# Block 2 on one core: the tile in front of a large norm is computed for x first, then for the context

### What does this kernel compute?

```python
def ffn_half_step(s, m, i, norm_g, w_in, w_out):
    h = modulate(rmsnorm(s, norm_g), m, i)
    gu = h @ w_in
    y = (jax.nn.silu(gu[..., :D_FF]) * gu[..., D_FF:]) @ w_out
    return s + 0.5 * gate(m, i) * y
...
    for l in range(DEPTH):
...
        xs = ffn_half_step(xs, m_x, 0, ffn1_norm[l], ffn1_w_in[l], ffn1_w_out[l])
        cs = ffn_half_step(cs, m_c, 0, ffn1_norm[l], ffn1_w_in[l], ffn1_w_out[l])

        hx = modulate(rmsnorm(xs, mix_norm[l]), m_x, 1)
        hc = modulate(rmsnorm(cs, mix_norm[l]), m_c, 1)
        px = hx @ w_in[l]
...
        xs = xs + gate(m_x, 1) * mix_x
        xs = ffn_half_step(xs, m_x, 2, ffn2_norm[l], ffn2_w_in[l], ffn2_w_out[l])
        if not last:
...
            cs = cs + gate(m_c, 1) * mix_c
            cs = ffn_half_step(cs, m_c, 2, ffn2_norm[l], ffn2_w_in[l], ffn2_w_out[l])
    return rmsnorm(xs, final_norm)
```

### What does the change do?

Two-stream norms behind a product (the four named above) are marked `two`. The tile in front of them is computed by `parted`: its matmuls 256 columns wide, all of x and then all of the context, in two banks; the statistic of x is taken after the first five chunks' matmuls of the context. ScalarE and VectorE norm the 8 chunks of x, with the context's last residual update and square after the first two, then the 8 chunks of the context. TensorE takes the statistic of the context after the modulation units, and then the next phase's first two units for x (the second lagging six chunks) and after that for the context, each product 256 columns wide.

```diff
@@ -729,9 +732,13 @@
         def norm_mod(l, i, nseg):
-            return norm_x(nseg, None, h2_hi, h2_lo,
+            spec = norm_x(nseg, None, h2_hi, h2_lo,
                           bias=lambda c, s: mods[:, l, 3 * i * DC + c, s:s + 1],
-                          gain_of=lambda c, s: mod_gs[:, l, i, c, s:s + 1], split=l == DEPTH - 1 and i == 1)
+                          gain_of=lambda c, s: mod_gs[:, l, i, c, s:s + 1])
+            if nseg == 2 and (l, i) != (0, 0):
+                spec["two"] = [dict(chunks=[[(resid(c, s), s * SEQ, SEQ)] for c in range(DC)], off=s * SEQ, width=SEQ,
+                                    bank=(stat, op_)[s], scale=spec["scale"], jobs=spec["jobs"][s::2]) for s in range(2)]
+            return spec
         sg_conv = u1[:, :, 0:SEQ]
...
@@ -922,14 +933,42 @@
                     n("sum", 1)
                 n("norm", 1)
-            def unit(name, j, i, hi, lo, width, weights, c0=0, ring=2):
+            def norm_half(spec):
+                cols = slice(spec["off"], spec["off"] + SEQ)
+                if spec["off"] == 0:
+                    pe.wait_ge(s_sum, n("sum", DC - 1))
+                    n("sq", 2 * (DC - 1))
+                    pe.wait_ge(s_flat, n("norm"))
+                    pe.wait_ge(s_modout, n("mod"))
+                pe.matmul(spec["bank"][:, cols], ones, rstd[:, cols], start=True, stop=False)
+                pe.wait_ge(s_sq, n("sq", 1))
+                pe.matmul(spec["bank"][:, cols], ones, sq[:, n("sum") % 2, cols], start=False, stop=True).then_inc(s_sum, 1)
+                n("sum", 1)
+                n("norm", 1)
+            def parted(t, bank, other, weights, hi, lo, nk, spec):
+                for seg in range(2):
+                    cols = slice(seg * SEQ, (seg + 1) * SEQ)
+                    for k in range(nk):
+                        if seg and k == STAT_BEHIND:
+                            norm_half(spec["two"][0])
+                        wh, wl = weights(whi, k), weights(wlo, k)
+                        to = (bank, other)[seg][:, cols]
+                        pe.matmul(to, wh, hi[:, k, cols], start=(k == 0), stop=False)
+                        pe.matmul(to, wh, lo[:, k, cols], start=False, stop=False)
+                        ins = pe.matmul(to, wl, hi[:, k, cols], start=False, stop=(k == nk - 1))
+                    ins.then_inc((s_accx, s_acc)[seg], 1)
...
@@ -963,9 +1002,11 @@
                     for e, k in ((0, step), (1, step - lag)):
                         if not 0 <= k < DC:
                             continue
-                        if ph.s0 + e == 0 and k == 0:
+                        if e and k == 0:
+                            pe.wait_ge(s_lohalf, n("lohalf", 1))
+                        elif ph.s0 + e == 0 and k == 0:
                             pe.wait_ge(s_head_lo, 1)
-                        elif k == (4 if ph.s0 + e == 0 else 0):
+                        elif k == (4 if e or ph.s0 == 0 else 0):
                             pe.wait_ge(s_lo, ph.s0 + e + 1)
                         for m in range(2):
                             bank = bank_of(ph, e, m, 4)[:, 0:width]
@@ -974,10 +1015,24 @@
                             pe.matmul(bank, wh, hi[:, k, 0:width], start=(k == 0), stop=False)
                             pe.matmul(bank, wh, lo[:, k, 0:width], start=False, stop=False)
                             ins = pe.matmul(bank, wl, hi[:, k, 0:width], start=False, stop=(k == DC - 1))
-                            if k == DC - 1:
+                            if k == DC - 1 and not ctx_behind:
                                 ins.then_inc(s_acc, 1)
-            def down(name, hi, lo, width, c0, alo0):
+                if ctx_behind:
+                    for e in range(2):
+                        for k in range(DC):
+                            if e == 0:
+                                pe.wait_ge(s_hl, n("hl", 1))
+                            for m in range(2):
+                                bank = bank_of(ph, e, m, 4)[:, SEQ:2 * SEQ]
+                                cols = slice(k * 256 + m * P, k * 256 + m * P + P)
+                                wh, wl = (w[:, (ph.s0 + e) % 2, cols] for w in (whi, wlo))
+                                pe.matmul(bank, wh, hi[:, k, SEQ:2 * SEQ], start=(k == 0), stop=False)
+                                pe.matmul(bank, wh, lo[:, k, SEQ:2 * SEQ], start=False, stop=False)
+                                ins = pe.matmul(bank, wl, hi[:, k, SEQ:2 * SEQ], start=False, stop=(k == DC - 1))
+                                if k == DC - 1:
+                                    ins.then_inc(s_acc, 1)
+            def down(name, hi, lo, width, c0, alo0, spec=None):
                 ph = by_name[name]
...
                     pe.wait_ge(s_accfree, ph.t0 - 2 if j < 2 else ph.t0 if j < 4 else t - 3)
+                    if spec and j == DC - 1:
+                        pe.wait_ge(s_accfree, t - 2)
+                        parted(t, down_bank(ph, j), ctx_bank(ph), lambda w, k: w[:, s % 2, k * P:(k + 1) * P], hi, lo, FH, spec)
+                        continue
                     bank = down_bank(ph, j)[:, 0:width]
                     for k in range(FH):
                         if j == 0:
@@ -1298,23 +1357,29 @@
                 nm = f"2.{l}."
                 last = l == DEPTH - 1
-                def ffn(name, nseg, norm_spec):
-                    norm(norm_spec)
+                def ffn(name, nseg, norm_spec, after=None):
+                    two = norm_spec.get("two")
+                    if not two:
+                        norm(norm_spec)
                     if ("gap", name + ".up0") in SITES:
                         gap_mods(name + ".up0")
-                    first_units(name + ".up0", h2_hi, h2_lo, nseg * SEQ, nseg)
+                    if two:
+                        norm_half(two[1])
+                        first_units(name + ".up0", h2_hi, h2_lo, SEQ, 1, ctx_behind=True)
+                    else:
+                        first_units(name + ".up0", h2_hi, h2_lo, nseg * SEQ, nseg)
                     for h in range(2):
                         for j, i in steps(pe, FH, 2):
                             if h == 0 and i is None and j < 2:
                                 continue
                             unit(f"{name}.up{h}", j, i, h2_hi, h2_lo, nseg * SEQ, plain(256), ring=4)
-                        down(f"{name}.down{h}", a2_hi, a2_lo, nseg * SEQ, 0, n("alo", FH) - FH)
-                ffn(nm + "ffn1", 2, norm_mod(l, 0, 2))
-                norm(norm_mod(l, 1, 2))
+                        down(f"{name}.down{h}", a2_hi, a2_lo, nseg * SEQ, 0, n("alo", FH) - FH, after if h else None)
+                ffn(nm + "ffn1", 2, norm_mod(l, 0, 2), norm_mod(l, 1, 2))
                 gap_mods(nm + "in")
+                norm_half(norm_mod(l, 1, 2)["two"][1])
                 T = SEQ if last else 512
-                first_units(nm + "in", h2_hi, h2_lo, T, 1 if last else 2)
+                first_units(nm + "in", h2_hi, h2_lo, SEQ, 1, ctx_behind=not last)
                 for j in range(2, 4):
                     unit(nm + "in", j, None, h2_hi, h2_lo, T, plain(256), ring=4)
                 pe.wait_ge(s_accfree, by_name[nm + "q01"].t0)
@@ -1408,9 +1473,16 @@
                 n("job", len(pairs))
                 pe.wait_ge(s_olo, n("job"))
                 pe.wait_ge(s_c2lo, c2_done(l))
-                for j, i in steps(pe, 4):
-                    unit(nm + "out", j, i, h2_hi, h2_lo, T, plain(256))
-                ffn(nm + "ffn2", 1 if last else 2, norm_mod(l, 2, 1 if last else 2))
+                for j in range(4):
+                    unit(nm + "out", j, None, h2_hi, h2_lo, T, plain(256), upto=1 if j == 3 and not last else None)
+                spec = norm_mod(l, 2, 1 if last else 2)
+                if not last:
+                    ph = by_name[nm + "out"]
+                    t, s = ph.t0 + DC - 1, ph.s0 + 3
+                    pe.wait_ge(s_accfree, t - 1)
+                    parted(t, bank_of(ph, 3, 1), ctx_bank(ph), lambda w, k: w[:, s % 2, k * 256 + P:(k + 1) * 256],
+                           h2_hi, h2_lo, DC, spec)
+                ffn(nm + "ffn2", 1 if last else 2, spec, None if last else norm_mod(l + 1, 0, 2))
...
+            def round_two(spec, ph, between=None):
+                first, second = spec["two"]
+                def among_x(e):
+                    if e == 2:
+                        round_second(ph, 0)
+                        act.wait_ge(s_accfree, ph.t0)
+                        square(second, DC - 1)
+                    if e == DC - 1:
+                        take_root(second)
+                round_norm(first, among_x)
+                round_second(ph, 1)
+                round_norm(second, between)
...
@@ -2006,22 +2103,23 @@
             def flatten(spec):
-                w_ = spec["width"]
+                w_, off = spec["width"], spec.get("off", 0)
                 if len(spec["chunks"]) < DC:
                     n("chunk", len(spec["chunks"]))
```

(114 more changed lines are left out.)

### Where does the old version spend its time?

The page is one execution under the profiler, slowest core; times in us unless marked ns, Lnnn a source line. Parts: engine busy times, 40 slices in busy tenths (PEclk is TensorE's granted clock), DMA queues, the critical chain, the costliest instruction groups (busy, mean ns, idle before and its releaser), DMA issues.

```text
span 2660.0 us, 47402 instructions
## 1 busy us (share of the span) xinstructions
PE 2570.2 (97%) x19893; PEld 2245.7 (84%) x19893; DVE 1482.8 (56%) x2153; ACT 1028.5 (39%) x1404; POOL 55.3 (2%) x76
## 2 busy tenths in 40 slices
PE   7999999999999999999999999999999999998999
PEld 6999899899899888888776778888788888866999
DVE  6877786777877643334535453333543333546655
ACT  4545564545466431222334432222322222344433
POOL 2003000000100000000000000000000000000000
PEclk9999999999999999999999999999999999999999
DMA  8577766657685652432536442332442433554573
GB/s 233 166 236 184 224 173 191 207 191 220 192 225 165 184 141 75 123 85 81 158 93 195 143 129 75 107 106 70 123 124 74 122 85 97 167 156 140 149 203 108
DMA packets 613845, 393.61 MB, mean 148 GB/s; under 512 B 47470, under 2 KB 609428, under 8 KB 613539
## 3 DMA queue, kind: packets, MB, share of 16 engines
q1 hardware_dynamic: 610623, 383.31, 49.9%
q0 software_dynamic: 2176, 6.42, 1.1%
q10 hardware_dynamic: 868, 1.31, 0.2%
HBM read 389.94 MB, written 1.05 MB: 147 GB/s over the span
## 4 chain that ended last, share of the span: by engine, by line
PE 88%; DVE 5%; ACT 2%; issue 1%; DMA 1%; DVEq 1%; POOL 1%; SPq 0%; ACTq 0%
PE acc L950 12%; PE acc L951 12%; PE acc L952 12%; PE scores L950 6%; PE scores L951 6%; PE scores L952 6%; PE scores L993 3%; PE scores L994 3%; PE scores L995 3%; PE acc L993 3%; PE acc L994 3%; PE acc L995 3%; PE stat L1120 1%; DVE hf L2051 1%; DVE wlo L1971 1%
## 5 line engine op out<-in xcount | busy, mean ns | idle before, releaser
L1450 ACT ACTIVATE whi<-raw 128x2048 fp32r<-128x2048 f32 (+3 forms) x346 | 568.9, 1647 | 845.3 <-PE acc L952 252.6
L1971 DVE TENSOR_TENSOR wlo<-raw,whi 128x2048 fp32r<-128x2048 f32 (+2 forms) x306 | 629.0, 2056 | 228.9 <-ACT whi L1450 228.4
L950 PE MATMUL acc<-h_hi,whi 128*128 128x256 f32 (+1 forms) x2052 | 661.5, 322 | 11.7 <-DVE u L2517 3.5
L951 PE MATMUL acc<-h_lo,whi 128*128 128x256 f32 (+1 forms) x2052 | 653.0, 318 | 0.0
L952 PE MATMUL acc<-h_hi,wlo 128*128 128x256 f32 (+1 forms) x2052 | 652.8, 318 | 0.0
L950 PEld LDWEIGHTS acc<-h_hi,whi 128*128 128x128 f32 x2052 | 388.8, 189 | 49.2 <-issue 9.5
L951 PEld LDWEIGHTS acc<-h_lo,whi 128*128 128x128 f32 x2052 | 388.9, 190 | 28.5 <-issue 1.2
L952 PEld LDWEIGHTS acc<-h_hi,wlo 128*128 128x128 f32 x2052 | 388.6, 189 | 27.5
L950 PE MATMUL scores<-h_hi,whi 128*128 128x256 f32 (+1 forms) x960 | 319.8, 333 | 1.9 <-DVE wlo L1971 1.7
L951 PE MATMUL scores<-h_lo,whi 128*128 128x256 f32 (+1 forms) x960 | 318.0, 331 | 0.0
L952 PE MATMUL scores<-h_hi,wlo 128*128 128x256 f32 (+1 forms) x960 | 317.9, 331 | 0.0
(11 more groups left out here) (306 smaller groups left out, 3474.9 us busy)
## 6 DMA issues: line engine op xcount, KB each, us to landing
raw<-in_ffn_w_in_dram SPq DMA_DIRECT2D x176, 512.0 KB, 5.1
raw<-in_w_mod_dram SPq DMA_DIRECT2D x72, 1024.0 KB, 5.1
raw<-in_w_in_dram SPq DMA_DIRECT2D x62, 1024.0 KB, 5.8
raw<-in_w_up_dram SPq DMA_DIRECT2D x88, 512.0 KB, 5.2
raw<-in_ffn_w_out_dram SPq DMA_DIRECT2D x64, 704.0 KB, 4.6
raw<-in_w_down_dram SPq DMA_DIRECT2D x32, 704.0 KB, 4.6
raw<-in_w_out_dram SPq DMA_DIRECT2D x16, 1024.0 KB, 6.0
raw<-in_w_branch_dram SPq DMA_DIRECT2D x16, 512.0 KB, 6.3
```

Of the source, the lines that this page charges most:

```text
L950: pe.matmul(bank, wh, hi[:, c0 + k, 0:width], start=(k == 0), stop=False)
L951: pe.matmul(bank, wh, lo[:, c0 + k, 0:width], start=False, stop=False)
L1450: return act.activation(out_, in_, ACT.Copy, **kw)
L1971: dve.tensor_tensor(wlo[:, s % 2, 0:el], raw[:, slot, 0:el], f32(whi[:, s % 2, 0:el]), ALU.subtract).then_inc(s_lo, 1)
```

### How fast was the old version?

| what | before |
|---|---|
| time, median of three | 2659.37 us |
| the profiled execution | 2661.77 us, its span 2660.0 us |
| granted TensorE clock, mean | 0.995 |
| TensorE busy | 2570.2 us (97%) |
| VectorE busy | 1482.8 us (56%) |
| ScalarE busy | 1028.5 us (39%) |
| TensorE busy, 1287 to 1309 us (in front of `2.0.in`) | 19.24 of 22 us, clock 0.92 |
| TensorE busy, 1541 to 1563 us (in front of `2.0.ffn2`) | 17.45 of 22 us, clock 1.00 |
| TensorE busy, 1910 to 1932 us (in front of `2.1.ffn1`) | 17.43 of 22 us, clock 1.00 |
| TensorE busy, 2280 to 2302 us (in front of `2.1.in`) | 18.78 of 22 us, clock 1.00 |
| one low half of a weight unit on VectorE (128x1024), 1551.56 us | 1.22 us |
| one stat matmul call, 128x256 columns and 128x512 columns | 0.38 us and 0.59 us |
| modulation matmuls in the gap at 1546.67 us | 2.89 us |
| chain that ended last | PE 88%, DVE 5%, ACT 2% |

### What was predicted before the run?

TensorE was taken to bound the kernel except around block 2's four two-stream norms. Gains of 3 to 3.8 us at three and about 2.5 us at `2.0.ffn2` make 12 us, less residue 11 us: 2648 us, range 2642 to 2655 us.

### Faster or slower?

New time over old: 0.9978, so close to no change.

Timed side by side, the kernel before took 2659.75 us and the changed kernel 2652.89 us (medians of nine runs each); the ratio is 0.9978, with a 95% interval of 0.9970 to 0.9987. It is faster, by about 6 us by the ratio (the medians differ by 6.9 us), where 11 us were forecast.

The account below looks back on a forecast made before the run.

Parts of the forecast that it names:

- What TensorE loses at a norm: In front of `2.0.ffn2`, some 5.6 us are lost between last tile and gapless running; the change leaves about 1 us.
- The transposes: At the four two-stream norms of block 2, the change was said to halve them; no separate time given.
- That x's products cover the context's norm: At the changed norms, x's 96 narrow products (11.4 us) were to cover most of the context's norm.
- The strongest way to the other side: At the norms: context's first chunk 5 us after x's products, narrow pairs add 5 us, 2665 us; slower: chance 0.05.
- The price of narrow matmuls: At each changed norm, two at 0.12 us replace one at 0.23 us: about 0.01 us per pair, 1.3 us per norm.
- The gains per norm: At the four two-stream norms: net 3 to 3.8 us for three, about 2.5 us in front of `2.0.ffn2`.
- The term for `2.1.in`: In front of the last layer's `in` product: a net gain of 3 to 3.8 us, as for two other norms.

### Why was the prediction right in direction and mis-sized?

**The main cause of the outcome.** The change pays at three of its four norms and not at the fourth, in front of `2.1.in`, the last layer's `in` product. At the three, the traces give 3.7, 2.6 and 2.9 us less (in front of `2.0.in`, `2.0.ffn2` and `2.1.ffn1`). At the fourth, TensorE finishes the first units (the products of the next phase's first two blocks of weights) 3.5 us earlier and then stands still for 5.9 us, because the third unit's weights were loaded late: the second weight unit's second half, whose rounding frees the raw buffer, is now rounded by VectorE behind x's eight normed chunks. With that half put back inside x's norm at this one place, the wait was gone and the kernel took 2648.5 us against 2661.7 us for the kernel before (ratio 0.9948, 0.9934 to 0.9961). In the same session the kernel with the change at the other three norms alone took 2651.9 us (ratio 0.9964, 0.9952 to 0.9976), so by these medians the fourth norm brings 3.4 us once its wait is gone. The change as it stands was timed in two other sessions, with ratios of 0.9978 (0.9970 to 0.9987) and 0.9969 (0.9957 to 0.9982). With the change at the fourth norm alone the ratio was 1.0003 (0.9992 to 1.0014).

**What TensorE loses at a norm: right, with a little more left over than forecast.** The prediction said that some 5.6 us are lost at a two-stream norm, between the last tile and full speed, because residual, square, statistic, inverse root and both streams' first chunk follow one another, and that about 1 us of it would stay. After the change the first product in front of `2.0.ffn2` came 5.3 us behind the tile instead of 8.1 us, and no wait followed in the 23.2 us of first units; with the tile one norm took 35.15 us instead of 37.78 us. Of the 5.3 us some 1.6 us are neither modulation matmuls (2.9 us) nor the context's statistic (0.8 us). The transposes were not halved, as the prediction had it: the spread of the inverse root took 0.45 us over 256 columns and 0.71 us over 512.

**That x's products cover the context's norm: right, for the same three norms.** The strongest way to the other side was that the context's first chunk would come 5 us late behind two weight halves and a second root. In front of `2.0.ffn2` VectorE did have to do all that, ahead of the context's first chunk at 1554.22 us, but TensorE had products of x until 1559.28 us. That way did not occur.

**The price of narrow matmuls: about right.** 1.3 us per norm was forecast. In front of `2.0.ffn2` the 192 narrow first-unit matmuls took 23.2 us where 96 wide ones at 0.227 us apart are 21.8 us, and the split tile adds 0.3 us, 1.7 us in all: a pair costs 0.013 us more than a wide one, not 0.01. In front of `2.1.in` only the tile pays it, since the first units there were 256 columns wide before the change too.

**The gains per norm, 2.5 us in front of `2.0.ffn2` and 3 to 3.8 us at each of the others: one term of the sum failed.** The 2.5 us at `2.0.ffn2` measured 2.6 us, and `2.0.in` and `2.1.ffn1` measured 3.7 and 2.9 us. The term for `2.1.in` was put at 3 us or more and measured nothing: 3.5 us from the earlier first units, 0.5 and 1.5 us from two later waits that shrink, against 5.9 us of new wait, a loss of 0.4 us. That is nothing beside the spread: two executions with the old code in that stretch took 386.6 and 385.4 us. The prediction looked at the chain up to the first units of x and counted the second weight half only as time in VectorE's line. It did not follow what that half releases. At the other three norms the context's 96 narrow products (11.5 us) lie between x's and the third unit and hide the same late load: in front of `2.0.ffn2` it starts at 1554.33 us, as soon as the half is rounded, and TensorE needs it only at 1570.80 us. The last layer's `in` computes only x in its first units, so nothing hides it. The prediction treated four norms as one kind although the code gives this one `ctx_behind=not last`.

That the place of the half is the cause, and not the rest of the change, was shown from the other side as well. The kernel before with only that half moved behind x's chunks waited 2.9 us at the same place, where it had waited for nothing. In time this shows only just, with a ratio of 1.0010 (1.0001 to 1.0019), as later waits shrank.

The profile says that the wait before the load is SyncE's, for VectorE's rounding: 15.6 us in the changed kernel, 11.2 us with the half early. Nothing of the load runs ahead of it: the half ends at 2287.17 us, the load starts at 2287.19 us, and the DMA share is 0.13 from 2282 to 2287 us and 0.87 from 2287.2 to 2294.1 us. The Trainium skill, "DMA: Bandwidth & Descriptors", section "Anatomy of one DMA — SWDGE (gpsimd) path", says of the DMA engines that they do not wait on semaphores: the wait is served by the issuing sequencer before dispatch. The section is about loads issued by GpSimd, and these are issued by SyncE; the trace agrees for them too, with the 0.02 us between the end of the half and the load.

**What stays open.** The norms' terms sum to 8.8 us (3.7 + 2.6 + 2.9 - 0.4), more than the 5.9 us that the first session's ratio stands for. The intervals of the two sessions are 3.5 to 8.0 us and 4.8 to 11.4 us, so the sum lies just above the first and inside the second. The traces put the difference in the granted clock. In them, from 951 us (the end of the first units of `2.0.ffn1`) to the end, the changed kernel is 7.4 us shorter: the 8.8 us, and 1.2 us for the lower-clock stretch that the execution before had among the attention heads, less 2.5 us between the `kv` product of the last layer and the end (331.2 us against 328.6 us). There the profiled executions fall into two groups, by whether the kernel has the change at the first three norms:

| kernel | change at the first three norms | `kv` to the end | granted clock |
|---|---|---|---|
| before | no | 328.6 us | 1.00, 2400 to 2450 us |
| before, with the half moved late | no | 328.4 us | 1.00, 2400 to 2450 us |
| change in front of `2.1.in` alone | no | 328.9 us | 1.00, 2400 to 2450 us |
| changed | yes | 331.2 us | 0.79, 2421 to 2429 us |
| changed, second execution | yes | 331.1 us | 0.79, 2408 to 2424 us |
| changed, with the half early | yes | 329.5 us | 0.79, 2415 to 2423 us |
| change at the first three norms alone | yes | 330.8 us | 0.63, 2408 to 2416 us |

The code of this part is the same in the changed kernel and in the one with the change in front of `2.1.in` alone. So in these executions 0.9 to 2.6 us of the gain are lost to a lower clock behind the last norm, which the prediction's sum has no term for. Why the clock falls there, and whether it always does, no run shows.

The first profiled execution of the changed kernel had lost 3.2 us by 951 us. That is spread between executions: others with the same code in block 1 got there at 950.30, 950.85, 951.11 and 955.42 us.

### What carries over to other kernels?

When work is moved back in an engine's order, list what it releases, not only how long it takes: here 1.2 us of rounding held the buffer for a load that took 5.3 to 6.9 us, with 4.2 us of rounding behind it. Check the sum at each place where the pattern is used: the work that TensorE still has at the load's start, against load plus rounding. Do so above all at the place that has less work to cover with. And when a stage is sped up, the next wait to look for is the one whose start was tied to the slower order.

### What did the runs show of the hardware?

The new wait was followed by a stretch at half clock. The granted clock of the changed kernel from 2296 to 2306 us, in the view of windows (span, then busy time and instructions of TensorE, its weight loads, VectorE, ScalarE and GpSimd, the clock, the DMA share and GB/s):

```profile
2296.00:2306.00 10.00, 7.62 (x41) 7.62 (x42) 7.91 (x10) 4.77 (x10) 0.00 (x0) 0.66 0.74 222
```

TensorE had stood still from 2292.5 to 2298.4 us, and 48 matmuls then took 8.4 us instead of 5.6 us (0.12 us apart). A mean of 0.66 is the lower level, 1.2 GHz, for part of the window and 2.4 GHz for the rest; the second execution of the changed kernel shows 0.67 from 2294 to 2302 us, behind its 5.6 us. This did not add to the total of the stretch: the kernel before paid as much later, behind its 2.7 us wait, where 72 matmuls took 11.3 us and in the changed kernel 8.6 us. The Trainium skill, "TensorE: Matmul & The Clock Gate", section "What's actually happening", gives idle time as what takes the array to half clock. These rows agree.

The same load of 1 MB took from 5.3 to 6.9 us, from issue to its use by ScalarE, in five executions, and the wait moved with it: 3.4 us at the shortest load and 5.9 us at the longest, in two kernels with the same order around it. Of the 2.5 us between them 1.6 us are the load and 0.8 us the work that TensorE still had (6.0 against 5.2 us). What made the load shorter or longer was not measured.
